# Expert tokens gathered as a rounded half and a remainder in one bank, one ACT copy a round

**Profile.** The page is one execution under the profiler, slowest core; times in us unless marked ns, Lnnn a source line. Parts: engine busy times, 40 slices in busy tenths (PEclk is TensorE's granted clock), DMA queues, the critical chain, the costliest instruction groups (busy, mean ns, idle before and its releaser), DMA issues.

```text
span 2570.2 us, 28041 instructions
## 1 busy us (share of the span) xinstructions
PE 2374.5 (92%) x11430; PEld 1979.7 (77%) x11430; DVE 1886.0 (73%) x1882; ACT 1422.2 (55%) x1440; POOL 87.8 (3%) x100
## 2 busy tenths in 40 slices
PE   7998997998998999899798998969999999999997
PEld 6887786886886887688686888868777787777875
DVE  6766746666677665666675456769999999899997
ACT  5434644343443563434464435648777777777775
POOL 0000400000000210000100001000000000000000
PEclk9998998999999999899899999979999999999999
DMA  9754335675664533675334554339898899999985
GB/s 357 281 218 155 129 142 208 266 274 200 254 270 148 178 133 132 253 294 213 108 130 149 188 180 141 131 110 332 335 348 315 322 339 333 328 327 328 346 325 197
DMA packets 82979, 605.20 MB, mean 235 GB/s; under 512 B 9344, under 2 KB 9504, under 8 KB 13072
## 3 DMA queue, kind: packets, MB, share of 16 engines
q1 hardware_dynamic: 79488, 591.50, 62.2%
q0 software_dynamic: 3344, 11.58, 1.4%
HBM read 602.00 MB, written 1.05 MB: 235 GB/s over the span
## 4 chain that ended last, share of the span: by engine, by line
PE 69%; DVE 17%; ACT 7%; DMA 4%; issue 2%; POOL 0%; SPq 0%; DVEq 0%; ACTq 0%; POOLq 0%
PE bank L422 21%; PE bank L424 21%; PE bank L423 21%; DVE w_lo L1373 8%; ACT w_hi L1012 4%; DMA raw<-in_moe_up 4%; PE bank L469 1%; PE bank L543 1%; PE bank L502 1%; PE bank L895 1%; DVE hidden L1906 1%; PE bank L685 1%; DVE xt_lo L1423 1%; DVE ht_lo L1915 1%; DVE stats L1445 0%
## 5 line engine op out<-in xcount | busy, mean ns | idle before, releaser
L1373 DVE TENSOR_TENSOR w_lo<-raw,w_hi 128x2048 fp32r<-128x2048 f32 x515 | 1177.1, 2293 | 344.6 <-ACT w_hi L1012 342.4
L1012 ACT ACTIVATE w_hi<-raw 128x2048 fp32r<-128x2048 f32 x515 | 980.9, 1911 | 264.8 <-PE bank L424 235.8
L422 PE MATMUL bank<-w_hi,xt_hi 128*128 128x512 f32 x1744 | 701.2, 402 | 39.2 <-DVE w_lo L1373 33.5
L424 PE MATMUL bank<-w_hi,xt_lo 128*128 128x512 f32 x1744 | 687.4, 394 | 1.4 <-issue 1.4
L423 PE MATMUL bank<-w_lo,xt_hi 128*128 128x512 f32 x1744 | 688.0, 394 | 0.0
L422 PEld LDWEIGHTS bank<-w_hi,xt_hi 128*128 128x128 f32 x1744 | 333.7, 191 | 108.4 <-issue 38.4
L424 PEld LDWEIGHTS bank<-w_hi,xt_lo 128*128 128x128 f32 x1744 | 332.5, 191 | 73.8 <-issue 1.8
L423 PEld LDWEIGHTS bank<-w_lo,xt_hi 128*128 128x128 f32 x1744 | 333.7, 191 | 65.7
L422 PE MATMUL bank<-w_hi,ht_hi 128*128 128x512 f32 x792 | 309.5, 391 | 20.7 <-DVE ht_lo L1915 13.2
L424 PE MATMUL bank<-w_hi,ht_lo 128*128 128x512 f32 x792 | 308.6, 390 | 0.0
L423 PE MATMUL bank<-w_lo,ht_hi 128*128 128x512 f32 x792 | 308.3, 389 | 0.0
(11 more groups left out here) (326 smaller groups left out, 2360.1 us busy)
## 6 DMA issues: line engine op xcount, KB each, us to landing
raw<-in_moe_up SPq DMA_DIRECT2D x176, 1024.0 KB, 6.8
raw<-in_ffn_up SPq DMA_DIRECT2D x88, 1024.0 KB, 8.3
raw<-in_moe_down SPq DMA_DIRECT2D x88, 1024.0 KB, 6.9
raw<-in_mix_in SPq DMA_DIRECT2D x60, 1024.0 KB, 4.9
ada_w<-in_ada SPq DMA_DIRECT2D x32, 1536.0 KB, 6.4
raw<-in_ffn_down SPq DMA_DIRECT2D x44, 1024.0 KB, 6.3
raw<-in_dense_up SPq DMA_DIRECT2D x22, 1024.0 KB, 4.9
raw<-in_mix_out SPq DMA_DIRECT2D x16, 1024.0 KB, 5.0
```

What stands on the lines that cost most here:

```text
L422: pe.matmul(dst, hi_l, hi_r, start=start, stop=False, skip_group_check=skip)
L424: return pe.matmul(dst, lo_l, hi_r, start=False, stop=stop, skip_group_check=skip)
L1012: act.activation(hi_unit(n), raw_unit(n), ACT.Copy).then_inc(hi_made, 1)
L1373: dve.tensor_tensor(lo_unit(n), raw_unit(n), hi_unit(n).bitcast(F32), ALU.subtract).then_inc(lo_made, 1)
```

**Old kernel.**

| what | value |
|---|---|
| median of 3 runs | 2569.89 us (2567.68 to 2571.56) |
| profiled execution, its own time | 2571.55 us |
| its span | 2570.2 us |
| PE busy | 2374.5 us, 92% |
| DVE busy | 1886.0 us, 73% |
| ACT busy | 1422.2 us, 55% |
| HBM read | 602.00 MB |
| chain that ended last | PE 69%, DVE 17%, ACT 7%, DMA 4%, issue 2% |

**Computes.**

```python
def moe_swiglu(h, router_w, w1, w3, w2):
    logits = (h @ router_w).astype(jnp.float32)
    top_v, top_i = lax.top_k(logits, TOP_K)
    probs = jax.nn.softmax(top_v, axis=-1)
    gates = jnp.sum(jax.nn.one_hot(top_i, N_EXPERTS, dtype=jnp.float32) * probs[..., None], axis=-2)
    gates = gates.astype(h.dtype)
    y = jnp.zeros_like(h)
    for e in range(N_EXPERTS):
        y = y + gates[..., e:e + 1] * swiglu_2(h, w1[e], w3[e], w2[e])
    return y
```

**Change tried.** A block of 128 rows is now gathered without adding the two parts: `h_hi` of the tokens goes to the left half of a bank and `h_lo` to the right half, and one ACT copy takes both to `xt` or `xe`, which now hold the halves side by side. DVE has no part in it. There are eight rounds of one block instead of four of two, behind the transpositions of turns 3 to 10, and the token list of the next expert (`slots_dve`) is made at turn 2 and not at turn 3. The number and the shape of the gather's matmuls stay the same; ACT makes eight copies of 128x512 instead of four, and DVE's four subtractions fall away.

```diff
@@ -216,8 +216,8 @@
         with ExitStack() as before_experts:
             y = sb("y", [P, TILES, D], F32, before_experts)
         out_hi = sb("out_hi", [P, TILES, D], F32R)
-        xt_hi = sb("xt_hi", [P, KT, SEQ], F32R)
-        xt_lo = sb("xt_lo", [P, KT, SEQ], F32R)
+        xt = sb("xt", [P, 2, KT, SEQ], F32R)
+        xt_hi, xt_lo = xt[:, 0, :, :], xt[:, 1, :, :]
         with ExitStack() as mixer_view:
             ws = sb("ws", [P, HEADS, P], F32, mixer_view)
             scores_x = sb("scores_x", [P, HEADS, P], F32, mixer_view)
@@ -311,8 +311,7 @@
 
 
         h_hi, h_lo = sb("h_hi", [P, TILES, D], F32R), sb("h_lo", [P, TILES, D], F32R)
-        slots_hi = (xt_hi, sb("xe_hi", [P, KT, SEQ], F32R))
-        slots_lo = (xt_lo, sb("xe_lo", [P, KT, SEQ], F32R))
+        slot_in = (xt, sb("xe", [P, 2, KT, SEQ], F32R))
         to_slot = sb("to_slot", [P, TILES, SEQ], F32R)
         from_slot = sb("from_slot", [P, TILES, SEQ], F32R)
         slot_iota = sb("slot_iota", [P, SEQ])
@@ -360,7 +359,7 @@
         mod_v, mod_a, mod_p = signal("mod_v"), signal("mod_a"), signal("mod_p")
         route_v, route_a, route_p = signal("route_v"), signal("route_a"), signal("route_p")
 
-        slots_made, gathered, gather_hi, gather_lo = sem("slots_made"), sem("gathered"), sem("gather_hi"), sem("gather_lo")
+        slots_made, gathered, gather_kept = sem("slots_made"), sem("gathered"), sem("gather_kept")
         slots_turned, from_made = sem("slots_turned"), sem("from_made")
         out_hi_made, out_lo_made, scattered, summed = sem("out_hi_made"), sem("out_lo_made"), sem("scattered"), sem("summed")
 
@@ -855,27 +854,28 @@
                                      start=m == 0, stop=m == len(parts) - 1)
             last.then_inc(*route_p.did("ranked"))
             yield from claim(4, 5, 6, 7)
-            for r in range(4):
-                gather_pe(0, r, 4 + r)
+            for k in range(KT):
+                if k >= 4:
+                    pe.wait_ge(gather_kept, k - 3)
+                gather_pe(0, k, 4 + k % 4)
             pe.wait_ge(*(yield route_v, "counts"))
 
         TURNED = 5 * FF_TURNS
 
-        def gather_pe(x_of, r, b):
+        def gather_pe(x_of, k, b):
+
             pe.wait_ge(slots_made, x_of + 1)
-            for k in range(2):
-                cut = slice((2 * r + k) * P, (2 * r + k + 1) * P)
+            cut = slice(k * P, (k + 1) * P)
+            for part, h in enumerate((h_hi, h_lo)):
                 for tile in range(TILES):
-                    pe.matmul(banks[b][:, k * SEQ:(k + 1) * SEQ], h_hi[:, tile, cut], to_slot[:, tile, :],
-                              start=tile == 0, stop=False)
-                    last = pe.matmul(banks[b][:, k * SEQ:(k + 1) * SEQ], h_lo[:, tile, cut], to_slot[:, tile, :],
-                                     start=False, stop=tile == 1)
+                    last = pe.matmul(banks[b][:, part * SEQ:(part + 1) * SEQ], h[:, tile, cut], to_slot[:, tile, :],
+                                     start=tile == 0, stop=tile == 1)
             last.then_inc(gathered, 1)
 
         def expert_up_pe(x_of, j, second):
             n = first["expert", x_of] + (3 * j - 1 if j else 0)
-            hi_x, lo_x = slots_hi[x_of % 2], slots_lo[x_of % 2]
-            pe.wait_ge(gather_lo, 4 * (x_of + 1))
+            hi_x, lo_x = (slot_in[x_of % 2][:, part, :, :] for part in range(2))
+            pe.wait_ge(gather_kept, KT * (x_of + 1))
             for u in range(2):
                 hi, lo = tiles_of(hi_unit(n + u)), tiles_of(lo_unit(n + u))
                 pe.wait_ge(lo_made, n + u + 1)
@@ -943,13 +943,13 @@
                             last = pe.transpose(banks[3][:, st * SEQ + tile * P:st * SEQ + (tile + 1) * P],
                                                 to_slot[:, tile, st * P:(st + 1) * P].bitcast(F32), ident[:, :])
                     last.then_inc(slots_turned, 1)
-                if j in (5, 6, 7, FF_TURNS - 1) and x_of < EXPERTS - 1:
-                    r = min(j - 5, 3)
-                    if r == 0:
+                if j >= FF_TURNS - KT and x_of < EXPERTS - 1:
+                    k = j - (FF_TURNS - KT)
+                    if k == 0:
                         pe.wait_ge(from_made, x_of + 1)
                     else:
-                        pe.wait_ge(gather_lo, 4 * (x_of + 1) + r)
-                    gather_pe(x_of + 1, r, 3)
+                        pe.wait_ge(gather_kept, KT * (x_of + 1) + k)
+                    gather_pe(x_of + 1, k, 3)
             expert_down_pe(x_of, FF_TURNS - 1, second)
 
         def branch_on(x_of):
@@ -1285,13 +1285,13 @@
             for tile in range(TILES):
                 act.activation(h_hi[:, tile, :], y[:, tile, :], ACT.Copy).then_inc(*route_a.did(("h_hi", tile)))
 
-        def gather_act(x_of, r, b):
-            act.wait_ge(gathered, 4 * x_of + r + 1)
-            act.activation(slots_hi[x_of % 2][:, 2 * r:2 * r + 2, :], bank_rows(b), ACT.Copy).then_inc(gather_hi, 1)
+        def gather_act(x_of, k, b):
+            act.wait_ge(gathered, KT * x_of + k + 1)
+            act.activation(slot_in[x_of % 2][:, :, k, :], bank_rows(b), ACT.Copy).then_inc(gather_kept, 1)
 
         def experts_act():
-            for r in range(4):
-                gather_act(0, r, 4 + r)
+            for k in range(KT):
+                gather_act(0, k, 4 + k % 4)
             for x_of in range(EXPERTS):
                 n0 = first["expert", x_of]
                 for j in range(FF_TURNS):
@@ -1307,8 +1307,8 @@
                     if j == 1:
                         act.wait_ge(slots_turned, x_of + 1)
                         act.activation(from_slot[:, :, :], bank_rows(3), ACT.Copy).then_inc(from_made, 1)
-                    if j in (5, 6, 7, FF_TURNS - 1) and x_of < EXPERTS - 1:
-                        gather_act(x_of + 1, min(j - 5, 3), 3)
+                    if j >= FF_TURNS - KT and x_of < EXPERTS - 1:
+                        gather_act(x_of + 1, j - (FF_TURNS - KT), 3)
                 split_hi(n0 + FF_UNITS + 3)
                 act.wait_ge(unit_used, n0 + FF_UNITS)
                 for tile in range(TILES):
@@ -1867,11 +1867,6 @@
                                          chosen[:, tile, x_of:x_of + 1], ALU.is_equal, ALU.mult)
             last.then_inc(slots_made, 1)
 
-        def gather_dve(x_of, r, b):
-            dve.wait_ge(gather_hi, 4 * x_of + r + 1)
-            dve.tensor_tensor(slots_lo[x_of % 2][:, 2 * r:2 * r + 2, :], bank_rows(b),
-                              slots_hi[x_of % 2][:, 2 * r:2 * r + 2, :].bitcast(F32), ALU.subtract).then_inc(gather_lo, 1)
-
         def out_dve(x_of):
 
             for tile in range(TILES):
@@ -1894,8 +1889,6 @@
 
         def experts_dve():
             slots_dve(0)
-            for r in range(4):
-                gather_dve(0, r, 4 + r)
             for x_of in range(EXPERTS):
                 n0 = first["expert", x_of]
                 for j in range(FF_TURNS):
@@ -1914,12 +1907,9 @@
                     dve.wait_ge(ht_hi_made, at + 1)
                     dve.tensor_tensor(ht_lo[:, :, :], bank_rows(2), ht_hi[:, :, :].bitcast(F32), ALU.subtract).then_inc(
                         ht_lo_made, 1)
-                    if x_of < EXPERTS - 1:
-                        if j == 3:
-                            dve.wait_ge(slots_turned, x_of + 1)
-                            slots_dve(x_of + 1)
-                        if j in (5, 6, 7, FF_TURNS - 1):
-                            gather_dve(x_of + 1, min(j - 5, 3), 3)
+                    if j == 2 and x_of < EXPERTS - 1:
+                        dve.wait_ge(slots_turned, x_of + 1)
+                        slots_dve(x_of + 1)
                 split_lo(n0 + FF_UNITS + 3)
                 out_dve(x_of)
             sum_dve(EXPERTS - 1)
```

**Effect.** Change in run time: +0.35%.

The changed kernel takes 2580.3 us (median of 5 runs, 2576.07 to 2583.11); the kernel before took 2570.74 us beside it (5 runs). The ratio is 1.0035 with a 95% interval of 1.0020 to 1.0051: slower by 0.35%, where 2561 us was forecast.

A forecast was written before the change was run, and what follows sets the result against it. The prediction took PE to pace the turns: 1.7 us of stalls back less 0.5 us paid, net 1.2 us per expert, 8 us over seven, plus 0.6 us from the first gather, sum -9 us: 2561 us, range 2551 to 2572 us.

The forecast's parts named there:

- DVE gives up 19 us: In the experts, four subtractions of 0.68 us each leave DVE, 19 us over seven; little comes straight off the end.
- A gather round of half the size costs PE half: In gather turns, eight matmuls cost PE 0.95 us; their number stays, and half a round costs 0.5 us.
- Spreading the rounds brings back 1.7 us of weight stalls per expert: Small rounds reach stalled turns 3, 4, 8 and 9, and DVE frees raw slots earlier: 1.7 us back per expert.
- At turn 10 PE waits anyway: PE waits up to 2.0 us for ht_lo, hiding a 0.95 us round; half moves to a paying turn, 0.5 us.
- The first gather saves 0.6 us: The first gather, without its last subtraction, saves 0.6 us more, once in the kernel.
- The strongest way to end slower: In four more turns, ACT's copy and wait delay w_hi: 0.3 us each, 8 us, 2578 us; slower by over 0.2%: 0.12.

The follow-up runs named there:

- four filling matmuls: The changed kernel with four more matmuls of 256 columns on PE behind the gather of turn 10, into a free bank nobody reads: 2587.74 us, ratio 1.0085.

**Why the prediction was wrong.**

The kernel became 0.35% slower (2580.3 us against 2570.74 us), where 2561 us was forecast. **The main cause is that the change shortened the work with which PE filled its wait at turn 10 of each expert, and the longer standstill was followed more often by a drop of TensorE's clock from 2.4 to 1.2 GHz.** At turn 10, the last of an expert, PE waits for DVE's `ht_lo` ahead of the last down product. The gather's last round gave it eight matmuls to do there and now gives it four. The wait went from 1.67 to 2.10 us in the mean, and a drop of 3.4 us followed it in 4 of 7 experts instead of none (drops of any origin between turn 10 and the next expert's turn 1: 5 against 2). That stretch took 23.3 to 23.5 us in both kernels where no drop fell in it, and 24.7 to 25.1 us with a drop behind the wait, so the four drops cost 5.6 us.

Two experiments show it. With twelve matmuls of no use put into that wait of the changed kernel it took 2567.67 us; with 24 matmuls added instead to a program that is never run, which moves the code much as the filling does, it took 2574.75 us. That is 7.1 us for what follows the unfilled wait. And the kernel before, with only its last gather round moved from turn 10 to turn 8 and the work of ACT and DVE as it was, was slow too, 2582.73 us, 1.0063 of its time, with a drop behind the wait in all seven experts.

- *DVE gives up 19 us, and as PE sets the pace, little of it comes off the end*: right. The 28 subtractions of the seven experts were 19.1 us in sum, and DVE was busy 18.8 us less in the whole kernel; turns 1 to 10 of the eight experts took 642.34 us against 642.03 us.
- *A gather round of half the size costs PE half*: right. A turn without a gather took 8.42 us, one with a whole round 9.37 us, and one with half a round now takes 8.89 us.
- *Spreading the rounds brings back 1.7 us of weight stalls per expert, 12 us in all*: too large, and its reason isn't shown. Over turns 1 to 10 of the seven experts with a gather the time fell from 565.75 to 564.72 us, while seven half rounds of 0.47 us instead of three whole ones of 0.95 us lie there, 0.45 us more of PE per expert. So about 1.0 + 3.2 = 4 us came back. The four kernels that gather in these same turns and differ in filling or in the place of the code took 563.8 to 567.0 us there, so this is 2 to 5 us at best. Nor need it be the spreading: with two blocks a round in the old turns, and DVE's subtractions gone, the same stretch took 562.01 us, 3.7 us less than before. On the other side, moving a whole round of the kernel before to turn 8 put 0.95 us more of PE's work into each of seven experts' turns, and turns 1 to 10 took 641.60 us against 642.03 us, so a stall was filled there. Which of the two brought the time back in the changed kernel isn't separated. ACT's waits for weights did not go away either: 21.2 us in 28 waits against 17.1 us in 16, over five experts.
- *At turn 10 PE waits anyway, so a whole round hides there; half of it moves to a turn that pays, 0.5 us per expert*: as a sum of busy times this held. **It is the step that failed: it took the wait as free, whatever its length, and put what follows it at nothing.** The wait's own half microsecond did cost nothing, as it said. The drops behind it cost 5.6 us in the profile. From turn 10 to turn 1 of the next expert the seven times went from 168.15 to 173.08 us in sum, 4.9 us more, since stops elsewhere in that stretch cost about 1 us less.
- *The first gather saves 0.6 us*: PE's wait ahead of the first up product did shrink from 1.41 to 0.73 us, and a standstill of 4.77 us in the first expert, for which the profile shows nothing that PE waited for, took it back:

```profile
1730.19 0.38 PE L895 MATMUL bank<-ident,hidden 128*128 128x128 f32 x2 [4.77 <-issue]
```

- *The strongest way to end slower is that ACT's copies hold back the weights, 0.3 us in each of four turns, 2578 us*: the direction came out and the time is near, but the mechanism is not the one measured, so the nearness is luck. Turns 1 to 10 took 642.34 us against 642.03 us with the copies in them. With all eight copies of ACT but two blocks a round in the old turns, the kernel took 2572.08 us, 1.0015 of before.

What stays open: where PE's code lies was worth as much as the change. With eight matmuls per expert added in a program that is never run, the changed kernel went from 2580.3 to 2590.67 us, and with 24 added to 2574.75 us. So a part of the 9.6 us, which these runs can't fix exactly, belongs to the place of the code and not to the schedule. Of the 8.6 us between the two profiles, 2.57 us lie ahead of the experts, in code that does the same in both. The 3 us that remain with two blocks a round are not explained either.

**What to carry to other kernels.**

Where PE waits for another engine in a fixed place, independent matmuls in that wait can earn more than their own time, because a longer standstill may be followed by some microseconds at half clock; before moving such work elsewhere, look at the granted clock behind the wait. Spreading work evenly helps only as far as it doesn't empty the one place where it was free. And before a difference of half a per cent in a long, branching program is put down to an edit, run a control that moves the code and changes no executed instruction.

**What the runs showed of the hardware.**

A wait of 2.1 us on PE, once in some 105 us of otherwise dense matmuls, was followed by a drop to 1.2 GHz in 17 of 21 cases (the changed kernel and the two with matmuls added only to the program never run); it lasted 3.4 us in 16 of them and 6.8 us in one. Waits of 2.4 to 3.8 us were followed by one in 7 of 7 (the kernel before with its last round in turn 8). In the three kernels with 1.7 us in the mean (before, four filling matmuls, two blocks a round) it was 2 of 21, behind waits of 1.5 and 2.1 us, while one of 2.6 us and one of 2.0 us had none. Waits of 0.7 us (twelve filling matmuls) had none in 7. The length alone doesn't decide, but around 2 us half a microsecond of wait mostly decides over some 1.5 us more.

PE's stops without a releaser, behind branches, went from 2.8 to 16.6 us in sum with the place of the code, the executed work being the same, and to 24.4 us with four filling matmuls; single ones reached 6.1 us. They go with a transfer of code. The profiles list a queue of the kind "instruction", which moves 16 KB at a time, and in the kernel with four filling matmuls one such packet falls in the stop from 1826.3 to 1832.3 us:

```profile
q8 instruction: 1, 0.02, 1.0%
```

Over all eight traces, from the first expert on, PE has 16 stops over 2 us without a releaser. In 15 of them a packet of this queue landed 1.2 to 1.6 us before PE went on, and in the last one 2.2 us, while the queue brings a packet only every 17 us in the mean.

The Trainium skill, page "Runtime: NRT & Kernel Launch", section "Instruction fetch mechanics", says that a taken branch breaks the sequential prefetch of code, and that a target outside the pages at hand stops the engine for a fetch. The traces agree, with the packet that lands just ahead of the end of 15 of 16 stops. That the queue's packets are PE's code is read from its name and from this timing; no run shows it by itself.
